# Sums of squares by DVE alone, four V items accumulated together, an earlier q16 in an eight-core encoder layer

**Profiler page.** One profiled execution on the slowest core, in us unless ns is written; L12 is line 12 of the kernel. 1 busy time (PEld: TensorE's weight loads), 2 busy tenths in 40 slices (PEclk: granted clock), 3 DMA queues, 4 the chain that ended last, 5 costly groups with the idle time before them and its releaser, 6 DMA issues.

```text
span 1564.6 us, 23659 instructions; the slowest of 8 cores (1545.8 to 1564.6 us)
## 1 busy us (share of the span) xinstructions
PE 1460.5 (93%) x7425; PEld 713.1 (46%) x7556; DVE 620.1 (40%) x816; ACT 520.3 (33%) x851; POOL 419.9 (27%) x313
## 2 busy tenths in 40 slices
PE   0999899989999999999999999988999899899999
PEld 0344344434444444444444455545666544344444
DVE  2663243252270333333320488815666625112211
ACT  2352342331452444444431222245777600000000
POOL 2231210220220666666660233303343210100000
PEclk9999999999999999999999999998999999999999
DMA  9676756234734223223336423269775495975554
GB/s 205 199 218 212 135 173 192 67 135 148 143 115 105 60 63 74 62 68 75 75 87 156 108 85 91 58 204 261 225 196 198 158 253 93 173 190 160 151 154 142
DMA packets 148500, 221.66 MB, mean 142 GB/s; under 512 B 10720, under 2 KB 112736, under 8 KB 137568
## 3 DMA queue, kind: packets, MB, share of 16 engines
q1 hardware_dynamic: 126224, 177.68, 36.3%
q0 software_dynamic: 22160, 42.47, 17.2%
HBM read 203.86 MB, written 58.72 MB: 168 GB/s over the span
## 4 chain that ended last, share of the span: by engine, by line
PE 73%; DMA 9%; DVE 5%; ACT 5%; issue 3%; POOL 3%; SPq 1%; ACTq 0%; DVEq 0%; POOLq 0%
PE ps_pacc L815 37%; PE ps_py L988 12%; PE ps_pacc L811 8%; PE ps_po L972 5%; DMA sb_xr<-x_own 3%; DMA sb_xq<-x_t 3%; DVE sb_sqb L1097 2%; POOL sb_xacc L683 2%; PE ps_pnum L936 2%; ACT sb_sqb L1004 2%; PE ps_psc L899 2%; PE ps_pden L938 2%; PE ps_psc L895 2%; DMA VR<-sb_ot 1%; DVE sb_hTb L1108 1%
## 5 line engine op out<-in xcount | busy, mean ns | idle before, releaser
L815 PE MATMUL ps_pacc<-sb_hTa,sb_wbf 128*128 128x512 bf16 x2505 | 562.3, 380 | 3.0 <-issue 0.2
L815 PEld LDWEIGHTS ps_pacc<-sb_hTa,sb_wbf 128*128 128x128 bf16 x2560 | 251.0, 98 | 304.5 <-issue 5.8
L815 PE MATMUL ps_pacc<-sb_hTb,sb_wbf 128*128 128x512 bf16 x753 | 169.3, 381 | 0.8
L683 POOL TENSOR_TENSOR sb_xacc<-sb_xacc,sb_sqb 128x512 f32<-128x512 f32 x70 | 88.6, 1265 | 172.7 <-DVE sb_sqb L1097 172.6
L696 POOL TENSOR_TENSOR sb_ot<-sb_t 32x512 bf16<-32x512 f32 x80 | 100.5, 1256 | 113.1 <-DVE sb_t L1191 112.7
L988 PE MATMUL ps_py<-sb_wo,sb_mixA 128*128 128x512 bf16 x503 | 120.7, 380 | 10.3 <-DVE sb_yo L1248 8.2
L1078 ACT ACTIVATE sb_PT<-ps_psc 128x512 bf16<-128x512 f32 x192 | 110.6, 596 | 46.9 <-PE ps_psc L899 46.9
L811 PE MATMUL ps_pacc<-sb_wbf,sb_hTa 128*128 128x512 bf16 x512 | 116.7, 391 | 6.8 <-DVE sb_hTa L1108 6.8
L988 PE MATMUL ps_py<-sb_wo,sb_mixF 128*128 128x512 bf16 x501 | 121.0, 382 | 0.5
L1248 DVE TENSOR_TENSOR sb_yo<-ps_py,sb_xr 128x512 f32<-128x512 f32 x64 | 44.3, 692 | 188.5 <-PE ps_py L988 123.0
L815 PEld LDWEIGHTS ps_pacc<-sb_hTb,sb_wbf 128*128 128x128 bf16 x768 | 75.6, 98 | 92.9 <-issue 3.4
(11 more groups left out here) (88 smaller groups left out, 1597.0 us busy)
## 6 DMA issues: line engine op xcount, KB each, us to landing
sb_xq<-x_t SPq DMA_DIRECT2D x40, 1024.0 KB, 11.0
sb_wbf<-w_in POOLq DMA_DIRECT2D x32, 1024.0 KB, 10.2
sb_xr<-x_own SPq DMA_DIRECT2D x64, 256.0 KB, 3.5
y<-sb_yo SPq DMA_DIRECT2D x64, 256.0 KB, 2.5
VR<-sb_ot SPq DMA_DIRECT2D x64, 128.0 KB, 4.4
KS<-sb_ot SPq DMA_DIRECT2D x64, 128.0 KB, 2.0
US<-sb_ug SPq DMA_DIRECT2D x64, 128.0 KB, 1.9
sb_kT<-KS SPq DMA_DIRECT2D x8, 1024.0 KB, 6.4
```

The lines of the kernel that those rows point to most:

```text
L683: h.tensor_tensor(out=xacc[block % 2][:], in0=xacc[block % 2][:], in1=sqb[m % 2][:, 0, :], op=ALU.add).then_inc(s_xa, 1)
L815: m = h.matmul(pacc[a][:], lhsT=wbf[:, sl, c, 128 * it.sub:128 * it.sub + 128], rhs=src[:, c, :], start=c == 0, stop=c == 15)
```

**Starting point.**

| | us |
|---|---|
| median of 3 runs (1570.23 to 1574.72) | 1574.01 |
| profiled execution, its own time | 1566.48 |
| its span, core 4, the slowest | 1564.6 |
| spans of cores 0, 2, 6 | 1562.5, 1564.2, 1562.6 |
| spans of cores 1, 3, 5, 7 | 1547.6, 1546.3, 1545.8, 1550.2 |
| TensorE busy | 1460.5 (93%) |
| DVE, ACT, POOL busy | 620.1, 520.3, 419.9 |
| waits of TensorE for POOL's sums of squares (core 4) | 51.4 |

**Reference program.**

```python
h = _rmsnorm(x, rms_gain)                       # over D_MODEL = 2048
proj = jnp.einsum('bsd,de->bse', h, w_in)       # 2048 -> 6144
q, k, v, g_a, u_f, g_f = jnp.split(proj, [A, 2 * A, 3 * A, 4 * A, 4 * A + F], axis=-1)   # A = F = 1024
q = _partial_rope(_rmsnorm(q.reshape(B, S, N_HEADS, HEAD_DIM), q_norm_gain))
k = _partial_rope(_rmsnorm(k.reshape(B, S, N_HEADS, HEAD_DIM), k_norm_gain))
attn = _dilated_attention(q, k, v).reshape(B, S, A)      # (window, dilation) = (128,1), (512,4), (2048,16)
attn = attn * jax.nn.silu(g_a.astype(jnp.float32))
four = _fourier_mix(u_f, w_fourier) * jax.nn.silu(g_f.astype(jnp.float32))
mix = jnp.concatenate([attn, four], axis=-1).astype(x.dtype)
return x + jnp.einsum('bse,ed->bsd', mix, w_out)
```

**Patch.** It has five parts. (1) DVE makes both adds of a pair, straight into `xacc`, the second waiting for the first; POOL's `pool_x_sum` is gone, and the square two pairs later waits for DVE alone. (2) TensorE runs the first four items of V together, quarter by quarter of the features (`pe_first_items`), and waits for weight units 0 and 1 before. (3) SP waits for unit 1 instead of unit 0 ahead of the loads of block 1, and the squares of block 1 begin at item 2 instead of 0. (4) POOL's copy of the first head's q waits only for the folds of the Fourier branch and the load of q; the waits for everything else stand at the second head. (5) `PT` and `q16` change places in SBUF.

```diff
-X_FROM = {1: 0, 2: 8, 3: 16, 4: 34, 5: 46, 6: 66, 7: 74, 8: 96, 9: 104}
+X_FROM = {1: 2, 2: 8, 3: 16, 4: 34, 5: 46, 6: 66, 7: 74, 8: 96, 9: 104}
...
-            h.wait_ge(d_w[0], 16)
+            h.wait_ge(d_w[1], 16)
             sp_load_x(h, 1, 0)
...
-            for m in range(8):
-                pool_x_sum(h, m)
             loaded = 4
             for n in range(len(ITEMS) + 2):
-                if n in X_SQUARES:
-                    pool_x_sum(h, X_SQUARES[n])
-                    pool_x_sum(h, X_SQUARES[n] + 1)
                 if n == 12:
                     pool_load_unit(h, loaded)
...
+            h.wait_ge(s_fe, 8)
+            h.wait_ge(s_p0, 16)
             h.wait_ge(s_fq, 8)
             for hd in range(8 + 1):
+                if hd == 1:
+                    h.wait_ge(s_acc, len(ITEMS))
...
+        def pe_first_items(h):
+            h.wait_ge(d_w[0], 16)
+            h.wait_ge(d_w[1], 16)
+            for quarter in range(4):
+                h.wait_ge(s_h, quarter + 1)
+                for it in ITEMS[:NA]:
+                    for c in range(4 * quarter, 4 * quarter + 4):
+                        m = h.matmul(pacc[it.n][:].rearrange("p (u e) -> p u e", u=2),
+                                     lhsT=tokens(it)[:, c, 128 * it.tile:128 * it.tile + 128], rhs=wbf[:, 0:2, c, :],
+                                     start=c == 0, stop=c == 15)
...
-                block, k = (m - 2) // 8, (m - 2) % 8
-                if k == 0:
-                    h.wait_ge(s_xh, m - 1)
-                else:
-                    h.wait_ge(s_xa, 7 * block + k)
+                h.wait_ge(s_xh, m - 1)
...
+            h.wait_ge(s_xh, m)
+            h.tensor_tensor(out=acc[:], in0=acc[:], in1=sq2[:, 0, :], op=ALU.add).then_inc(s_xa, 1)
+            h.wait_ge(s_xa, 7 * block + k)
+            h.tensor_tensor(out=acc[:], in0=acc[:], in1=sq2[:, 1, :], op=ALU.add).then_inc(s_xh, 1)
```

More of the change, by code:

```diff
@@ L335, in build @@
                 gaT = SB(s2, "gaT", [128, NT], BF16)
+                PT = SBn(s2, "PT", NP, [128, 512], BF16)
                 q16 = SB(s2, "q16", [128, NT], BF16)
-                PT = SBn(s2, "PT", NP, [128, 512], BF16)
                 mk = SB(s2, "mk", [128, MASK_COLS], BF16)
@@ L391, in build @@
         s_xs = sem("s_xs")
+        s_xa = sem("s_xa")
         s_xh = sem("s_xh")
-        s_xa = sem("s_xa")
         s_sum = sem("s_sum")
@@ L672, in pool_load_unit @@
                         ).then_inc(d_w[u % NW], 16)
-        def pool_x_sum(h, m):
-            block, k = m // 8, m % 8
-            if k == 0:
[L679 to L684, removed]
         def pool_rotate(h, it):
@@ L742, in pool_program @@
                     pool_fold_odd(h, ITEMS[n].head)
[L745 to L751, removed]
+            h.wait_ge(s_fe, 8)
+            h.wait_ge(s_p0, 16)
             h.wait_ge(s_fq, 8)
             for hd in range(8 + 1):
+                if hd == 1:
+                    h.wait_ge(s_acc, len(ITEMS))
+                    h.wait_ge(s_evD, N_EV["dve"])
+                    h.wait_ge(s_evA, N_EV["act"])
+                    for o in range(NO):
+                        h.wait_ge(d_ot[o], 16 * OT_STORES[o])
+                    for k in range(NG):
+                        h.wait_ge(d_ug[k], 16 * 64 // NG)
                 if hd < 8:
@@ L780, in pe_x_sum @@
         def pe_x_sum(h, block):
-            h.wait_ge(s_xa, 7 * block + 7)
+            h.wait_ge(s_xh, 8 * block + 8)
             if block >= 2:
@@ L818, in pe_item @@
                     m.then_inc(s_acc, 1)
+        def pe_first_items(h):
[8 more added lines that the diff above has]
+                                     start=c == 0, stop=c == 15)
+                        if c == 15:
+                            m.then_inc(s_acc, 1)
         def pe_maps(h):
@@ L856, in pe_proj @@
             pe_x_sum(h, 0)
-            for n in range(len(ITEMS) + 2):
+            pe_first_items(h)
+            for n in range(NA, len(ITEMS) + 2):
                 if n < len(ITEMS):
@@ L1092, in dve_x_pair @@
             block, k = m // 8, m % 8
+            acc, sq2 = xacc[block % 2], sqb[m % 2]
             h.wait_ge(s_xs, m + 1)
[L1094 to L1097, removed]
+            if k == 0:
+                if block >= 2:
+                    h.wait_ge(s_sum, block - 1)
+                h.tensor_tensor(out=acc[:], in0=sq2[:, 0, :], in1=sq2[:, 1, :], op=ALU.add).then_inc(s_xh, 1)
+                return
+            h.wait_ge(s_xh, m)
+            h.tensor_tensor(out=acc[:], in0=acc[:], in1=sq2[:, 0, :], op=ALU.add).then_inc(s_xa, 1)
+            h.wait_ge(s_xa, 7 * block + k)
+            h.tensor_tensor(out=acc[:], in0=acc[:], in1=sq2[:, 1, :], op=ALU.add).then_inc(s_xh, 1)
         def dve_x_norm(h, block):
```

**Forecast.** The prediction took TensorE, 93% busy, as the bound, so only its waits could be won. Terms -7.6 + 5.8 + 5.1 + 4.8 + 1.0 gave 9.1 us won, so 1574 - 9 = 1565, range 1556 to 1574.

**Outcome.** New time over old: 0.9945, so faster.

| | before | after | ratio, 95% interval |
|---|---|---|---|
| first session, 20 runs each, median us of all | 1575.2 | 1565.2 | |
| the same without the slow ones, 17 and 16 runs | 1574.0 | 1564.6 | 0.9945 (0.993 to 0.9959) |
| a later session, the same, 14 and 9 runs | 1566.9 | 1561.1 | 0.9955 (0.9937 to 0.9973) |
| profiled execution of the first session, slowest core | 1564.6 (core 4) | 1568.6 (core 2) | |
| core 4 in the same two profiles | 1564.6 | 1558.4 | |

The account below looks back on a forecast made before the run.

Parts of the forecast that it names:

- Adds, 0.69 and 1.58: Adds of squares on DVE alone: 0.69 us per add, a period of 1.58 per pair instead of 2.03.
- slower: Rival: DVE's add stays at 1.32 for a reason other than POOL, giving 1614 us; chance 0.05.
- Six small waits, +5.8: TensorE's waits before blocks 2, 3, 5, 6, 8 and 9 all vanish, 5.8 us won.
- Start, -7.6: Blocks 0 and 1: later features and an early unit 4 load delay block 1's sum and item 8, 7.6 us lost.
- Even turns: Rival: features move at 0.171 MB/us beside weights from the first byte; start costs 2.7, time 1560; chance 0.12.
- Block 4, +5.1: Wait before block 4 shrinks by 2.1 to 3.3 us and TensorE keeps its clock, 3.0 more.
- Block 7, +4.8: Wait before block 7 shrinks by 2.5 to 3.75 us; the clock just holds, 2.3 more.
- won waits come back: Rival: the clock falls in blocks 4 and 7 all the same and the start costs 10; time 1573; chance 0.18.
- q16, +1.0: First head's q copy: a 6.5 us wait for VA replaces the 6.83 for POOL, 1.0 us won.
- The end game: Output projection: TensorE's 8.2 us of waits for the residual add may change by half, 4 either way.
- Sum: All terms together on the profiled execution: 9.1 us won, forecast 1565.
- Base: Starting time: the profiled execution's 1566.5 us, with the median of the runs at 1574.0, 7.5 above.

Follow-up runs that it names:

- after_again: The changed kernel, unedited, timed again beside the kernel before in a later session: 1561.1 us, ratio 0.9955.
- adds_held: Kernel before with only the adds moved to DVE, and POOL's load of weight unit 4 held until block 2's adds: 1557.9 us, ratio 0.9934.
- earlier_7: after_held with block 1's squares and root two items earlier, plus block 7's last two quarters issued two items earlier: 1548.3 us, ratio 0.9881.
- q16_alone: Kernel before with only parts 4 and 5 of the change: 1564.9 us, ratio 0.9987.
- after_held: The changed kernel with POOL's load of weight unit 4 held until block 2's adds are done: 1556.2 us, ratio 0.9928.
- VA_two_queues: after_held with block 1's root, block 4's squares and block 7's loads earlier, plus VA's second half issued on ACT's queue: 1543.3 us, ratio 0.9843.
- earlier_4: after_held with block 1's squares and root two items earlier, plus block 4's squares two items earlier: 1556.6 us, ratio 0.9924.
- earlier_no_items: Kernel before with DVE adds, q16 behind the folds, unit 4 held, block 4's squares and block 7's loads two items earlier: 1547.5 us, ratio 0.9862.
- root4_ahead: VA_two_queues with block 4's squares and root two items earlier once more: 1544.7 us, ratio 0.9842.

**Why the prediction came out right, and where its steps missed.**

- *Adds, 0.69 and 1.58.* As predicted (0.69, 1.59). The rival *slower* fell with it. DVE's 1.32 was POOL's doing, since with POOL's adds gone all 150 adds of core 4 read 0.68 to 0.69.
- *Six small waits, +5.8.* Gone; in the mean over cores they were 5.5 and are 0.0 (0.4 in after_again).
- *Start, -7.6.* Five weight loads before 21, block 1's sum at 69.0 (70.8 predicted), the four items from 33.46 (33.8), items 4 to 6 to 62.6 (63.6), the two copies before the root as said, the root at 71.4 (73.9), item 8 to 85.6 (87.1). Block 2's sum is 5.9 later in the mean of the later profile (6.1 in the first). The cause is shown: with unit 4 held, 0.8 of it is left.
- *Even turns.* Block 1's fourth quarter landed at 63.9 on core 4, as far from the forecast's 66.2 as from the rival's 61.3. The prediction mixed two things here, packets and time. The Trainium skill (DMA: Bandwidth & Descriptors, Queues, rings and completion order) says that the turns go by packets. From 40.6 to 49.4 on core 4 of after they did, and the weights still had two thirds of the time, as each of their packets took longer:

```profile
q0 software_dynamic: 139, 1.01, 66.7%
q1 hardware_dynamic: 139, 1.01, 34.7%
```

  Before this, from 33.5 to 40.6, it was 133 packets of weights to 57 of features, and from 49.4 to 59.1 119 to 196, so the trace agrees with even turns in one stretch of three. Even turns by packets gave the features 1.01 MB in 8.8 us, 0.115 MB/us, less than the 0.171 that the rival took from the third stretch of the earlier trace rows, where they had 216 packets against 117.
- *Block 4, +5.1.* On core 4 a wait of 2.60 (3.3 predicted), restart at 199.6 with the clock at 1.00, as said. But not on the other cores that wait: cores 1, 2 and 3 waited 5.43, 6.95 and 3.78 and lost their clock, and core 2 ended last. The step generalised core 4; the wait depends on how late that core's stores are, 0 to 11 us in the runs here, and shorter adds take only 0.9 from the mean. This term was mis-sized for the core that ends last.
- *Block 7, +4.8: the step that missed.* The wait left was 4.27, not 3.75, and the clock fell all the same: 0.68 from 345.64 to 351.00. By the prediction TensorE had 0.2 us in hand. The fall came 4.4 us after the stop, some 0.1 behind the restart. On all eight cores of after, after_again and adds_held the clock fell here. The step took the moment of the fall from core 4 alone, 4.0 us after the stop. On the eight cores of that same profile of before it came 2.5 to 4.0 after the stop, and core 4's was the latest. Core 5 stopped at 328.75:

```profile
328.75:332.00 3.25, 0.00 (x0) 0.00 (x0) 2.21 (x2) 1.85 (x2) 1.74 (x3) 0.88 0.12 40
```

  A mean of 0.88 over 3.25 us is 0.8 us at the low level, so the fall came at 331.2, 2.5 after the stop. A wait of 3.75 outlasts that. Of 4.8, about 2.2 came (6.7 to 4.5 in the mean). The rival *won waits come back* was half right: it took block 7's clock on all cores and block 4's on three. earlier_7 shows that block 7's could be had, by an earlier load.
- *q16, +1.0.* The wait for VA stands in its place, 6.9 on core 4 (6.5 predicted). 2.3 by q16_alone, within the bounds of 0 and 2.9, and not told from zero.
- *The end game.* The waits for the residual's add were 8.2 on core 4 and are 4.5, inside the 4 that the range set aside.
- *Sum.* By the runs of the parts: adds 9.3 (15.7 predicted), q16 2.3 (1.0), the four items with the later features and root -2.7 and unit 4's load -4.8 (together -7.6 predicted), which makes 4.1; the later session measured 5.9. Each part has an interval of some 3 us. So blocks 4 and 7 were put some 6 us too high. That the first session's 9.4 lies so near to the forecast's 9 is in part luck.
- *Base.* The profile of before and the median it was held against differed by 7.5 us. That was a difference of sessions or chips: the later ones have medians of 1566.6 to 1567.2 for the same kernel, at most 0.7 above the profiled execution's 1566.5.

**What to carry to other kernels.**

An instruction that is taken away may have been holding something back by its waits alone: after DVE took POOL's adds, a weight load with no wait of its own went out 70 us early, and ate about half of what the adds had won (4.8 of 9.3 by the medians). When one work item is removed from an engine, go through what stands behind it on that engine and give each thing its own wait. A wait that is shortened may give its own length and no more, as block 7's did: at some 4 us TensorE's clock still fell. Look first for the load or the store that is late, since moving two loads by two items was worth some 6 us by the medians, against 9 for the whole rewrite of the adds. When the fall of the clock decides a term, read its moment on every core of the profile and not on one.

**What the runs showed of the hardware that was not expected.**

- In one session TensorE was granted 0.81 of its clock for 3.5 to 15 us at a time, nearly always while it was busy without a gap, at the same moments on cores of one die (about 44 to 56, 95 to 101 and 117 to 128 on cores 4 to 7; 125 to 141 on cores 0 and 1, 121 to 136 on 2 and 3). In a later session, on a chip that may be another, the same program had none of it. What set it off stays open.
- TensorE's clock went from 2.4 to 1.2 GHz when it had just restarted: on core 4 of after the reading is still 1.00 at 343 to 344 in the wait, and 0.68 over the 5.36 us from the restart at 345.64. At block 4 it held behind waits of 2.60 (core 4 of after) and 3.81 (core 6 of after_held), and fell behind 2.88 (core 1 of earlier_7) and 3.19 (core 7 of after_again). At block 7 it fell on every core of every kernel that waited there, 3.9 to 8.1 us.
- While POOL's queue loads weights with 92% of the DMA time, SP's queue is left with 10%, and stores of 128 KB land one in some 7 us (157 to 171 us, core 1 of VA_two_queues).
- One core or two of eight often wait 7 to 11 us at block 4 while most of the others wait under 1.5; which core it is changes (3 in earlier_4, 1 in earlier_no_items, 1 and 3 in VA_two_queues, 0 in root4_ahead). The slowest core's time then hides what seven cores have won: in root4_ahead seven cores are at 1524.9 to 1537.9, and the time is that of the eighth, 1543.2.
